# Block products of a feed-forward layer: who forms the weight sums' remainders, where two token sums are formed, and where two half products stand in the order

## The chip, the cores and the metric

One core of a Trainium2 chip. The metric is the device time of the kernel in microseconds (us), median of several runs.

## The reference

Two transformer layers over 560 tokens (512 prompt, 16 meta, 32 sample), width 1024: three mixing branches (latent attention, windowed attention, gated linear attention), then a feed-forward block of width 4096. The change lies in the feed-forward block alone:

```python
def _residual(x, mix, p):
    x = x + _rmsnorm(mix, p['g_post_mix'])
    f = jnp.square(jax.nn.relu(_rmsnorm(x, p['g_pre_mlp']) @ p['w_ff1'])) @ p['w_ff2']
    return x + _rmsnorm(f, p['g_post_mlp'])
```

## The kernel before

Activations lie with the width on the partitions and the 560 tokens in two halves of 280 on the free axis; each fp32 product is made of three fp32r products, of rounded parts ("hi") and remainders ("lo" = raw - hi), so every weight tile of 128x1024 is loaded, rounded on ScalarE and has its remainder formed on GpSimd before TensorE can use it. The second half of the first product (`ff1`, hidden tiles 16 to 31) is made in eight pairs of tiles per layer: a pair takes seven block products (Strassen-Winograd) instead of eight, 84 matmuls, on two weight tiles, three weight sums (s1, s2, s4; a fourth, s3, overwrites a block of the odd tile) and four token sums (t1 to t4, `t_sets`). The weight sums are formed on the vector engine, once the pair before has read the old ones, rounded on ScalarE, and their remainders formed on GpSimd ahead of the pair's two whole tiles. The token sums are formed once per layer, on the vector engine, while the second products `ff2 two` 8 to 11 run. Between two pairs stand two units of the second product (`ff2 two`: two output tiles from four hidden tiles, 48 matmuls each); between the last two pairs of a layer stands nothing, and after the last pair come `ff2` 24 to 31 (one output tile each, from eight hidden tiles), two of them in both halves of the tokens before the norm's interleaving begins. `run_order` sets TensorE's order, a plan made from it the other engines' order.

Of the kernel before, what the change touches and what calls it, by code (L numbers as in the profile page):

```python
# [25 lines left out]
P = 128  # L26
# [33 lines left out]
def plan_units():  # L60
# [30 lines left out]
HALF_GROUPS = range(2, 6)  # L91
KINDS = UNITS + [(kind, n) for n in STRASSEN for kind in ("ff1 even", "ff1 odd", "ff1 sums")] + [
    ("ff2 two", 4 * g + d) for g in HALF_GROUPS for d in range(4)]
# [3 lines left out]
def run_order():  # L97

    two = {g: [KIDX["ff2 two", 4 * g + d] for d in range(4)] for g in HALF_GROUPS}
    pair = [KIDX["ff1 sums", n] for n in STRASSEN]  # L100
    order = list(range(UIDX["ff2", 7] + 1))
    order += two[2] + pair[0:1]
    for i, g in enumerate((3, 4, 5)):
        order += two[g][0:2] + pair[2 * i + 1:2 * i + 2] + two[g][2:4] + pair[2 * i + 2:2 * i + 3]
    order += pair[7:8]
    return order + [UIDX["ff2", n] for n in range(24, 32)]
# [59 lines left out]
def build(nc, io, known):  # L166
    st = Steps(known)
    ctx = ExitStack()
    with ctx:
# [36 lines left out]
        def split_set(name, n, off):  # L206
# [10 lines left out]
                   at(f"t{i}_hi", [P, 4, HALF], F32R, r_oc + 4 * row * i + 2 * row)) for i in range(4)]  # L217
        by_k = lambda t: t.rearrange("p (k m) -> p k m", k=4)
# [207 lines left out]
        def program(block):  # L426
# [115 lines left out]
            def layer_plan(l):  # L542
# [102 lines left out]
                for u in RUN[next(dn):]:  # L645
                    kind, n = KINDS[u]
                    if u in V_MLP:
                        continue
                    if kind == "ff1 sums":
                        plan.append((l, ("strassen", u)))  # L650
                        continue
                    plan.append((l, ("half" if u in U_MIX + U_MLP else "dense", u) + ((0,) if u in U_MIX + U_MLP else ())))
                    if kind == "up_b":
                        plan.append((l, ("split_y", n)))
                    if (kind, n) == ("ff2", 7) or (kind == "ff2 two" and n in range(8, 11)):
                        plan.append((l, ("token sums", 0 if kind == "ff2" else n - 7)))
                    if u == U_MIX[-1]:
                        lap(l, "post_mix", "pre_mlp", (l, U_MIX), (l, V_MLP))
                        plan.append((l, ("pair", V_MLP[0:2], 1, None)))
                        plan.extend([(l, ("after", v, 1)) for v in V_MLP[0:2]] + [(l, ("free",))])  # L660
                        plan.extend([(l, ("half", v, 1)) for v in V_MLP[2:]])
# [40 lines left out]
            def slots_for(l, u):  # L702
                kind, n = KINDS[u]
                if kind.startswith("ff1 ") or kind == "ff2 two":
                    return [*BASE] if (kind, n) in (("ff2 two", 22), ("ff2 two", 23)) else [*MLP, SUMS] if n == ADJOINED[0] and kind != "ff2 two" else [*BASE, *MLP, SUMS]
                if kind in ("out", "ff1", "ff2"):
                    if kind == "out" or (kind == "ff1" and n < 8):
                        return [*MLP, *MIX] if u in U_MIX else [*BASE, *MIX] if u in V_MLP else [*BASE] if kind == "out" else [*BASE, *MLP]
                    if kind == "ff2" and n >= 24:
                        return [*MLP, *BASE, EDGE[3]] if u in U_MLP else [*BASE]  # L710
                    return [*BASE, *MLP]
                return [*EDGE, *BASE] if u < LAP + 2 else [*BASE]
# [14 lines left out]
            for l_ in range(DEPTH):  # L727
                for u in weights:
                    kind, n = KINDS[u]
                    if slot_of[l_, u] == SUMS:  # L730
                        guard_of[l_, u] = (l_, UIDX["ff1", KD - 1])
                    if kind in ("out", "ff1") and slot_of[l_, u] in [*MLP, *MIX]:
                        guard_of[l_, u] = (l_, UIDX["up_b", 6])
                    if slot_of[l_, u] in EDGE and (l_ > 0 or u > LAP + 2):
                        guard_of[l_, u] = (l_ if u > LAP + 2 else l_ - 1, KIDX["ff1 sums", STRASSEN[-1]])
# [5 lines left out]
            for l_, step in plan:  # L741
# [13 lines left out]
                if step == ("token sums", 1):  # L755
                    summed_for = l_
# [10 lines left out]
                while begun and split and most:  # L767
# [3 lines left out]
                    if KINDS[key[1]][0] == "ff1 sums":  # L771
                        n = KINDS[key[1]][1]
                        earlier = [slot_before[key[0], key[1] - i] for i in (1, 2)]
                        if summed_for < key[0] or n == ADJOINED[1] or (n > STRASSEN[0] and done_at[key[0], KIDX["ff1 sums", n - 2]] > now):
                            break
                        was = max(earlier, key=lambda c: done_at.get(c, 0))
                        was = was if was in done_at else None
                    if crossing and begun_at[key] - now > 5:
                        break
# [47 lines left out]
            def summed(u):  # L827

                kind, n = KINDS[u]
                if kind == "out":  # L830
                    return "post_mix", n
# [48 lines left out]
            def _(sp):  # L880
# [41 lines left out]
                for l, u in list(slot_of)[LAP:]:  # L922
# [3 lines left out]
                    if (l, u) in guard_of:  # L926
                        gl, gu = guard_of[l, u]
                        sp.wait_ge(pe_done, A("pe", f"dense {gu}", gl))
                    load(l, u)
# [33 lines left out]
            def _(pe):  # L963
# [69 lines left out]
                def strassen(u):  # L1033
                    n = KINDS[u][1]
                    for v in (u - 2, u - 1, u):
# [19 lines left out]
                    def token_sum(i):  # L1055
                        if n == STRASSEN[0]:
                            pe.wait_ge(act_done, A("act", f"t hi {i}"))
                            pe.wait_ge(dve_done, A("dve", f"t lo {i}"))
# [6 lines left out]
                    token_sum(0)  # L1065
                    product(s1, t1, mid, True, f"product 5 {u}")
# [430 lines left out]
            def _(act):  # L1497
# [33 lines left out]
                def token_sums(i):  # L1531
                    for j in ((0, 2), (1, 3), (), ())[i]:
                        act.wait_ge(dve_done, A("dve", f"t raw {j}"))
                        act.activation(t_sets[j][2][:, :, :], t_sets[j][0][:, :, :], ACT.Copy).then_inc(act_done, st.done("act", f"t hi {j}"))
# [9 lines left out]
                def evac(u, hfs):  # L1544
# [14 lines left out]
                    if kind == "ff2" and summed(u):  # L1559
                        for hf in hfs:  # L1560
                            act.wait_ge(dve_done, A("dve", f"evac {u} 0 {hf}"))
                            square(u, hf, facc[:, n - 24, H[hf]])
                    if evac_engine(kind) != "act":
# [48 lines left out]
                def square(u, hf, src):  # L1612

                    which, n = summed(u)
# [309 lines left out]
            def _(dve):  # L1924
# [22 lines left out]

                def token_sums(i):
                    raw = [t[0][:, :, :] for t in t_sets]
# [9 lines left out]
                    if i == 0:  # L1959
                        dve.wait_ge(pe_done, A("pe", f"dense {UIDX['ff2', KD - 1]}"))  # L1960
                        for j, a, b in ((0, (0, 1), (0, 0)), (2, (1, 1), (0, 1))):
                            link(dve.tensor_tensor(raw[j], part(h_hi, *a), part(h_hi, *b), ALU.subtract))
                            link(dve.tensor_tensor(raw[j], raw[j], part(h_lo, *a), ALU.add))
                            link(dve.tensor_tensor(raw[j], raw[j], part(h_lo, *b), ALU.subtract), f"t raw {j}")
                    if i == 1:
                        for j, a, t in ((1, (1, 1), 0), (3, (1, 0), 1)):
                            link(dve.tensor_tensor(raw[j], part(h_hi, *a), raw[t], ALU.subtract))
                            link(dve.tensor_tensor(raw[j], raw[j], part(h_lo, *a), ALU.add), f"t raw {j}")
                    if i == 2:
                        low(0)  # L1970
                        low(2)
                    if i == 3:
                        low(1)
                        low(3)

                def strassen(u):
# [28 lines left out]
                    dve.tensor_tensor(odd[:, H[0]], odd[:, H[0]], top, ALU.add).then_inc(dve_done, st.done("dve", f"evac {u} 1 0"))  # L2005

                def add_square(u, hf):
                    which, n = summed(u)
# [16 lines left out]
                def add_later(u, hf):  # L2025
                    add_waiting()
                    waiting.append((u, hf))

                def evac(u, outs, hfs):
# [6 lines left out]
                    for o in (range(outs_of(kind)[0]) if outs is None else outs):  # L2036
                        for hf in hfs:
# [51 lines left out]
                            elif kind == "ff2 two":  # L2089
                                g, m = n // 4, 2 * (n % 4) + o  # L2090
                                if hf == 0:
                                    last = f"evac {UIDX['ff2', m]} 0 1" if g == HALF_GROUPS[0] else f"evac {u - 4} {o} 1"
# [13 lines left out]
                            if summed(u):  # L2106
                                add_later(u, hf)
# [410 lines left out]
                for at_step, (l, step) in enumerate(order):  # L2518
# [12 lines left out]
                    elif step[0] == "w" and KINDS[step[1]][0] == "ff1 sums":  # L2531
                        if KINDS[step[1]][1] != ADJOINED[1]:
                            weight_sums(step[1])
                    elif step[0] == "strassen":
# [38 lines left out]
            def _(pool):  # L2573
# [4 lines left out]
                def w_lo(u):  # L2578
                    kind, n = KINDS[u]
                    if kind.startswith("ff1 "):  # L2580
                        pool.wait_ge(dve_done, A("dve", f"sum 2 {KIDX['ff1 sums', n]}"))
                    if kind == "ff1 sums":
                        for i, (raw, lo, hi) in enumerate(sums):
                            pool.wait_ge(act_done, A("act", f"w hi {u} {i}"))
                            pool.tensor_tensor(lo, raw, hi.bitcast(F32), ALU.subtract).then_inc(pool_done, st.done("pool", f"w lo {u}" if i == 2 else None))  # L2585
# [138 lines left out]
                for l, step in order:  # L2724
# [3 lines left out]
                    elif step[0] == "w" and (l, step[1]) not in on_dve:  # L2728
                        w_lo(step[1])
                    elif step[0] == "strassen":  # L2730
# [204 lines left out]
```

## Time and profile before

| what | us |
|---|---|
| time, median of 3 runs (lowest, highest) | 2297.72 (2296.68, 2297.78) |
| profiled execution, time and span | 2298.82, 2297.1 |
| busy: TensorE, vector engine, ScalarE, GpSimd | 2209.9, 1108.2, 1026.1, 1065.4 |
| layer 0, 860.00 to 887.00 (`ff2` 0 to 7): TensorE, vector engine busy | 27.00, 7.30 |
| layer 0, 887.00 to 915.00 (ahead of the first pair): TensorE, vector engine, GpSimd busy | 21.85, 27.66, 13.19 |
| layer 0, 965.00 to 990.00 (a middle pair and two `ff2 two`): the same three | 23.40, 11.36, 16.90 |
| layer 0, 1063.00 to 1083.00 (pair 6 and the time to pair 7): the same three | 11.16, 6.44, 9.10 |
| first pair of layer 0, 914.18 to 927.92 in the chain; of layer 1, 2050.42 to 2062.8 | 13.7; 12.4 |
| last pair of layer 1, in the chain | 13.41 |
| two remainders of token sums (128x1120, vector engine) from 902.25; two more from 908.34 | 4.74; 6.71 |
| a token operation of that size at 885.86, GpSimd idle | 1.32 |
| remainders of the weight sums on GpSimd before the last pair of layer 0, from 1076.50 and 1077.72 | 1.26 each |

Idle time of an engine counts only where TensorE waits for it; the chain of waits follows, backwards from the last instruction, what released each step. The granted clock was 1.00 in the stretches 860 to 887 and 965 to 990, 0.97 from 887 to 915 and 0.94 from 1063 to 1083; it was 0.90 from 915 to 940 and 0.84 from 1083 to 1097 us.

### The profile page before, as it was taken

The page shows a single profiled execution, that of the slowest core. Times are in us where ns is not written, and L with a number is a line of the kernel's source. Part 1 is how long each engine was busy: PE and PEld are TensorE (multiplying, and loading weights), DVE is VectorE, ACT ScalarE, POOL GpSimd, SP SyncE. Part 2 cuts the span into 40 slices and gives each one's busy share as a digit, 9 for nine tenths or more (in the row PEclk, how much of TensorE's full clock was granted, in tenths as well). Part 3 has the DMA queues.
Part 4 walks back from the last instruction along what each step waited for, and adds up shares of the span by engine and source line. Part 5 has one row for each costly group of instructions (what it writes and reads, how often), then busy time and mean ns, then how long its engine had stood idle before and what let it go on. Part 6 is the DMA issues. An engine that isn't in the chain of part 4 may idle for free.

```text
span 2297.1 us, 40739 instructions
## 1 busy us (share of the span) xinstructions
PE 2209.9 (96%) x16722; PEld 2111.4 (92%) x16722; DVE 1108.2 (48%) x2303; ACT 1026.1 (45%) x1939; POOL 1065.4 (46%) x830
## 2 busy tenths in 40 slices
PE   7999999999999998998999999999999999989987
PEld 7999988898999998997999998888999999989977
DVE  6677555525326106443576765455252270074434
ACT  4554434435555532343444554443355555333332
POOL 3333334445653654566423332344456626547652
PEclk9999999999999999999999999999999999999999
DMA  5122321122232222221321223111212412222221
GB/s 192 60 80 64 108 62 58 56 73 65 71 132 106 67 100 74 74 84 64 111 89 54 82 82 105 48 56 56 82 56 79 173 47 85 99 74 84 83 74 59
DMA packets 63992, 187.85 MB, mean 82 GB/s; under 512 B 8736, under 2 KB 17760, under 8 KB 63168
## 3 DMA queue, kind: packets, MB, share of 16 engines
q1 hardware_dynamic: 55584, 169.28, 22.3%
q10 hardware_dynamic: 8224, 15.97, 1.9%
q8 instruction: 133, 2.18, 0.4%
q14 instruction: 51, 0.42, 0.1%
HBM read 170.99 MB, written 10.89 MB: 79 GB/s over the span
## 4 chain that ended last, share of the span: by engine, by line
PE 80%; DVE 8%; POOL 5%; issue 3%; ACT 2%; DMA 1%; SPq 0%; DVEq 0%; ACTq 0%
PE dense L1027 38%; PE att L1027 19%; PE att L1051 5%; POOL wlo L2591 4%; PE dense L1051 2%; PE att L1381 1%; PE att L1291 1%; POOL h_lo L2585 1%; PE att L1311 1%; PE att L1148 1%; PE dense L1103 1%; DVE facc L2094 1%; PE att L1339 1%; PE att L1230 1%; PE att L1226 1%
## 5 line engine op out<-in xcount | busy, mean ns | idle before, releaser
L2591 POOL TENSOR_TENSOR wlo<-wraw,whi 128x1024 fp32r<-128x1024 f32 x245 | 591.4, 2429 | 418.5 <-ACT whi L1518 418.5
L1027 PE MATMUL dense<-h_hi,whi 128*128 128x280 f32 x1728 | 510.8, 296 | 2.4 <-DVE qr L2070 1.4
L1027 PE MATMUL dense<-h_lo,whi 128*128 128x280 f32 x1728 | 503.9, 292 | 0.0
L1027 PE MATMUL dense<-h_hi,wlo 128*128 128x280 f32 x1728 | 502.7, 291 | 0.0
L1518 ACT ACTIVATE whi<-wraw 128x1024 fp32r<-128x1024 f32 x302 | 310.8, 1049 | 109.6 <-DMA wraw<-in_w 108.1
L1027 PEld LDWEIGHTS dense<-h_hi,whi 128*128 128x128 f32 x1728 | 324.9, 188 | 14.1 <-issue 9.0
L1027 PEld LDWEIGHTS dense<-h_hi,wlo 128*128 128x128 f32 x1728 | 324.4, 188 | 0.7
L1027 PEld LDWEIGHTS dense<-h_lo,whi 128*128 128x128 f32 x1728 | 324.7, 188 | 0.0
L2596 POOL TENSOR_TENSOR hid_lo<-hid_raw,hid_hi 128x560 fp32r<-128x560 f32 (+1 forms) x76 | 95.3, 1259 | 254.2 <-ACT hid_hi L1538 183.0
L1027 PE MATMUL att<-hid_hi,whi 128*128 128x280 f32 x680 | 198.9, 293 | 8.7 <-DVE facc L2094 5.5
L1027 PE MATMUL att<-hid_lo,whi 128*128 128x280 f32 x680 | 197.9, 291 | 0.0
L1027 PE MATMUL att<-hid_hi,wlo 128*128 128x280 f32 x680 | 197.7, 291 | 0.0
L1027 PE MATMUL att<-h_hi,whi 128*128 128x280 f32 x672 | 197.1, 293 | 0.4 <-issue 0.4
L1027 PE MATMUL att<-h_lo,whi 128*128 128x280 f32 x672 | 195.7, 291 | 0.0
L1027 PE MATMUL att<-h_hi,wlo 128*128 128x280 f32 x672 | 195.4, 291 | 0.0
L1027 PEld LDWEIGHTS att<-hid_hi,whi 128*128 128x128 f32 x680 | 127.8, 188 | 10.1 <-DVE facc L2094 6.4
L1027 PEld LDWEIGHTS att<-h_hi,whi 128*128 128x128 f32 x672 | 126.3, 188 | 3.5 <-ACT sig L1557 1.6
L1027 PEld LDWEIGHTS att<-hid_hi,wlo 128*128 128x128 f32 x680 | 127.7, 188 | 0.1
L1027 PEld LDWEIGHTS att<-hid_lo,whi 128*128 128x128 f32 x680 | 127.8, 188 | 0.0
L1027 PEld LDWEIGHTS att<-h_hi,wlo 128*128 128x128 f32 x672 | 126.2, 188 | 0.3
L1027 PEld LDWEIGHTS att<-h_lo,whi 128*128 128x128 f32 x672 | 126.3, 188 | 0.0
L1527 ACT ACTIVATE hid_raw<-hid_raw 128x560 f32<-128x560 f32 x32 | 21.4, 670 | 207.7 <-DVE hid_raw L1990 192.7
(478 smaller groups left out, 5530.4 us busy)
## 6 DMA issues: line engine op xcount, KB each, us to landing
wraw<-in_w SPq DMA_DIRECT2D x270, 512.0 KB, 3.5
wraw<-in_w SPq DMA_DIRECT2D x64, 256.0 KB, 3.3
x_spill<-x ACTq DMA_DIRECT2D x2, 2240.0 KB, 6.9
x<-x_spill ACTq DMA_DIRECT2D x2, 2240.0 KB, 11.7
k_cat<-k_rope SPq DMA_DIRECT2D x16, 212.0 KB, 3.4
x<-in_x SPq DMA_DIRECT2D x4, 560.0 KB, 6.5
out_y_out<-x SPq DMA_DIRECT2D x4, 560.0 KB, 3.1
out_c_out<-ckv SPq DMA_DIRECT2D x2, 560.0 KB, 5.6
```

Source lines behind the costliest of these rows:

```text
L1027: mm = pe.matmul(bank(u, o, hf)[0:m, :], keys, b[:, k, H[hf]], start=(k == 0 and i == 0), stop=(k == kt - 1 and i == 2))
L1051: mm = pe.matmul(bank(u, *at_), w[a][:, k, :], x[b][:, k, :], start=(first and k == 0 and i == 0), stop=(k == 3 and i == 2), skip_group_ch ...
L1103: mm = pe.matmul(bank(u, 0, hf)[0:m, :], a[:, k, 0:m], b[:, k, H[hf]], start=(k == 0 and i == 0), stop=(k == KD - 1 and i == 2))
L1148: mm = pe.matmul(ps[:, PAIR_BANK[i], c0:c0 + 128], keys[:, c], late[:, c], start=(n_ == 1 and b == 0), stop=True, skip_group_check=True)
L1226: pe.matmul(dst, vtok[:, sb, 128 * vt:128 * vt + 128], amat[:, a:a + n], start=first, stop=False, skip_group_check=True)
L1230: mm = pe.matmul(dst, state[:, STATE_IN[sb], 128 * vt:128 * vt + 128], qe[:, a:a + n], start=False, stop=True, skip_group_check=True)
L1291: mm = pe.matmul(ps[0:n, pair + i, 0:512], src[:, k, a:a + n], wuv[:, k, :], start=(k == 0), stop=(k == KL - 1))
L1311: mm = pe.matmul(ps[:, S0 + a, 0:META + 128 * (i + 1)], q_cat[:, h, 128 * i:128 * i + 128], k_cat[:, h, K_META:K_FRAME + 128 * (i + 1)], s ...
L1339: pe.transpose(ps[:, T0 + a, 128 * kt:128 * kt + 128], pb[:, a, c0:c0 + 128], c_("ident"))
L1518: act.activation(whi[slot][:, :], wraw[slot][:, :], ACT.Copy).then_inc(act_done, st.done("act", f"w hi {u}"))
L2591: pool.tensor_tensor(wlo[slot][:, :], wraw[slot][:, :], whi[slot][:, :].bitcast(F32), ALU.subtract).then_inc(pool_done, st.done("pool", f" ...
L2596: pool.tensor_tensor(lo, raw, hi.bitcast(F32), ALU.subtract).then_inc(pool_done, st.done("pool", name))
```

## The change

Three things. The remainders of s1, s2 and s4 are formed on the vector engine (`sum_lows`) right behind the sums, and for the last pair behind the evacuation of the pair before; GpSimd goes straight to the whole tiles, and TensorE asks for the sums' remainders only ahead of its third block product. The token sums t1 and t3 are formed one operation at a time during `ff2` 0 to 5, in space of the norm's buffer, which until then a weight slot could use from `ff1` 7 on; t4's sum and remainder go to GpSimd. Of `ff2` 24 and 25 the first halves of the sum (`ff2 two` 24, hidden tiles 24 to 27) stand between the last two pairs, and the second halves (`ff2 two` 28, hidden tiles 28 to 31) behind the last. The weight slots that a unit may use are changed with it. The number of matmuls stays.

```diff
@@ -89,8 +89,9 @@
 HALF_GROUPS = range(2, 6)
+LAST_TWO = (24, 28)
 KINDS = UNITS + [(kind, n) for n in STRASSEN for kind in ("ff1 even", "ff1 odd", "ff1 sums")] + [
-    ("ff2 two", 4 * g + d) for g in HALF_GROUPS for d in range(4)]
+    ("ff2 two", 4 * g + d) for g in HALF_GROUPS for d in range(4)] + [("ff2 two", n) for n in LAST_TWO]
 KIDX = {u: n for n, u in enumerate(KINDS)}
@@ -102,8 +103,8 @@
         order += two[g][0:2] + pair[2 * i + 1:2 * i + 2] + two[g][2:4] + pair[2 * i + 2:2 * i + 3]
-    order += pair[7:8]
-    return order + [UIDX["ff2", n] for n in range(24, 32)]
+    order += [KIDX["ff2 two", LAST_TWO[0]], pair[7], KIDX["ff2 two", LAST_TWO[1]]]
+    return order + [UIDX["ff2", n] for n in range(26, 32)]
 
@@ -215,6 +216,8 @@
                    at(f"t{i}_hi", [P, 4, HALF], F32R, r_oc + 4 * row * i + 2 * row)) for i in range(4)]
+        t_raw = {0: at("t0_early", [P, 4, HALF], F32, work + 24 * row + 2 * 8192), 1: t_sets[1][0],
+                 2: at("t2_early", [P, 4, HALF], F32, work + 26 * row + 2 * 8192), 3: t_sets[3][0]}
         by_k = lambda t: t.rearrange("p (k m) -> p k m", k=4)
@@ -652,8 +655,10 @@
                         plan.append((l, ("split_y", n)))
-                    if (kind, n) == ("ff2", 7) or (kind == "ff2 two" and n in range(8, 11)):
-                        plan.append((l, ("token sums", 0 if kind == "ff2" else n - 7)))
+                    if kind == "ff2" and n in (0, 1, 2, 3, 4, 5, 7):
+                        plan.append((l, ("token sums", min(n, 6))))
+                    if kind == "ff2 two" and n in range(8, 11):
+                        plan.append((l, ("token sums", n - 1)))
                     if u == U_MIX[-1]:
@@ -702,12 +707,12 @@
                 if kind.startswith("ff1 ") or kind == "ff2 two":
-                    return [*BASE] if (kind, n) in (("ff2 two", 22), ("ff2 two", 23)) else [*MLP, SUMS] if n == ADJOINED[0] and kind != "ff2 two" else [*BASE, *MLP, SUMS]
+                    return [*BASE, *MLP] if kind == "ff2 two" and n < 12 else [*BASE, *MLP, SUMS]
                 if kind in ("out", "ff1", "ff2"):
                     if kind == "out" or (kind == "ff1" and n < 8):
                         return [*MLP, *MIX] if u in U_MIX else [*BASE, *MIX] if u in V_MLP else [*BASE] if kind == "out" else [*BASE, *MLP]
                     if kind == "ff2" and n >= 24:
-                        return [*MLP, *BASE, EDGE[3]] if u in U_MLP else [*BASE]
+                        return [*MLP, *BASE] if u == U_MLP[0] else [*MLP, *BASE, EDGE[3]] if u in U_MLP else [*BASE]
                     return [*BASE, *MLP]
@@ -728,7 +733,7 @@
                     if slot_of[l_, u] == SUMS:
-                        guard_of[l_, u] = (l_, UIDX["ff1", KD - 1])
+                        guard_of[l_, u] = (l_, KIDX["ff2 two", 8])
                     if kind in ("out", "ff1") and slot_of[l_, u] in [*MLP, *MIX]:
...
@@ -824,9 +830,11 @@
 
-            def summed(u):
+            def summed(u, o=0):
 
                 kind, n = KINDS[u]
+                if (kind, n) == ("ff2 two", LAST_TWO[1]):
+                    return "post_mlp", o
                 if kind == "out":
@@ -926,6 +934,8 @@
                         sp.wait_ge(pe_done, A("pe", f"dense {gu}", gl))
+                    if slot_of[l, u] == SUMS:
+                        sp.wait_ge(dve_done, A("dve", "t lo 2", l))
                     load(l, u)
@@ -1032,7 +1042,7 @@
                     n = KINDS[u][1]
-                    for v in (u - 2, u - 1, u):
+                    for v in (u - 2, u - 1):
                         pe.wait_ge(act_done, A("act", f"w hi {v}"))
@@ -1055,7 +1065,10 @@
                             pe.wait_ge(act_done, A("act", f"t hi {i}"))
-                            pe.wait_ge(dve_done, A("dve", f"t lo {i}"))
+                            if i == 3:
+                                pe.wait_ge(pool_done, A("pool", "t lo 3"))
+                            else:
+                                pe.wait_ge(dve_done, A("dve", f"t lo {i}"))
 
@@ -1063,6 +1076,7 @@
                     token_sum(0)
+                    pe.wait_ge(dve_done, A("dve", f"w lo {u}"))
                     product(s1, t1, mid, True, f"product 5 {u}")
@@ -1529,9 +1543,14 @@
                 def token_sums(i):
-                    for j in ((0, 2), (1, 3), (), ())[i]:
-                        act.wait_ge(dve_done, A("dve", f"t raw {j}"))
-                        act.activation(t_sets[j][2][:, :, :], t_sets[j][0][:, :, :], ACT.Copy).then_inc(act_done, st.done("act", f"t hi {j}"))
+                    if i == 6:
+                        act.wait_ge(pe_done, A("pe", f"dense {UIDX['ff2', KD - 1]}"))
+                    for j in {6: (0, 2), 7: (1,), 9: (3,)}.get(i, ()):
+                        if j == 3:
+                            act.wait_ge(pool_done, A("pool", "t raw 3"))
+                        else:
+                            act.wait_ge(dve_done, A("dve", f"t raw {j}"))
+                        act.activation(t_sets[j][2][:, :, :], t_raw[j][:, :, :], ACT.Copy).then_inc(act_done, st.done("act", f"t hi {j}"))
 
...
@@ -1945,8 +1969,13 @@
 
+                def sum_lows(u):
+                    for i, (raw, lo, hi) in enumerate(sums):
+                        dve.wait_ge(act_done, A("act", f"w hi {u} {i}"))
+                        dve.tensor_tensor(lo, raw, hi.bitcast(F32), ALU.subtract).then_inc(dve_done, st.done("dve", f"w lo {u}" if i == 2 else None))
+
                 def token_sums(i):
-                    raw = [t[0][:, :, :] for t in t_sets]
+                    raw = {j: t[:, :, :] for j, t in t_raw.items()}
 
@@ -1957,21 +1986,25 @@
                     if i == 0:
+                        dve.wait_ge(pe_done, A("pe", f"dense {UIDX['ff1', KD - 1]}"))
+                    if i < 6:
+                        j, a, b = ((0, (0, 1), (0, 0)), (2, (1, 1), (0, 1)))[i // 3]
+                        if i % 3 == 0:
+                            link(dve.tensor_tensor(raw[j], part(h_hi, *a), part(h_hi, *b), ALU.subtract))
+                        elif i % 3 == 1:
+                            link(dve.tensor_tensor(raw[j], raw[j], part(h_lo, *a), ALU.add))
+                        else:
+                            link(dve.tensor_tensor(raw[j], raw[j], part(h_lo, *b), ALU.subtract), f"t raw {j}")
+                    if i == 6:
                         dve.wait_ge(pe_done, A("pe", f"dense {UIDX['ff2', KD - 1]}"))
-                        for j, a, b in ((0, (0, 1), (0, 0)), (2, (1, 1), (0, 1))):
-                            link(dve.tensor_tensor(raw[j], part(h_hi, *a), part(h_hi, *b), ALU.subtract))
-                            link(dve.tensor_tensor(raw[j], raw[j], part(h_lo, *a), ALU.add))
-                            link(dve.tensor_tensor(raw[j], raw[j], part(h_lo, *b), ALU.subtract), f"t raw {j}")
-                    if i == 1:
-                        for j, a, t in ((1, (1, 1), 0), (3, (1, 0), 1)):
-                            link(dve.tensor_tensor(raw[j], part(h_hi, *a), raw[t], ALU.subtract))
-                            link(dve.tensor_tensor(raw[j], raw[j], part(h_lo, *a), ALU.add), f"t raw {j}")
-                    if i == 2:
+                        link(dve.tensor_tensor(raw[1], part(h_hi, 1, 1), raw[0], ALU.subtract))
+                        link(dve.tensor_tensor(raw[1], raw[1], part(h_lo, 1, 1), ALU.add), "t raw 1")
+                    if i == 7:
                         low(0)
                         low(2)
-                    if i == 3:
+                    if i == 8:
+                        dve.wait_ge(pool_done, A("pool", "t raw 3"))
                         low(1)
-                        low(3)
 
@@ -2003,9 +2036,11 @@
                     dve.tensor_tensor(odd[:, H[0]], odd[:, H[0]], top, ALU.add).then_inc(dve_done, st.done("dve", f"evac {u} 1 0"))
-
-                def add_square(u, hf):
-                    which, n = summed(u)
+                    if n == ADJOINED[0]:
+                        sum_lows(KIDX["ff1 sums", ADJOINED[1]])
+
+                def add_square(u, hf, o=0):
+                    which, n = summed(u, o)
                     i = SQ_ORDER.index((n, hf))
...
@@ -2531,6 +2566,7 @@
                             weight_sums(step[1])
+                            sum_lows(step[1])
                     elif step[0] == "strassen":
@@ -2577,12 +2613,7 @@
                     kind, n = KINDS[u]
-                    if kind.startswith("ff1 "):
-                        pool.wait_ge(dve_done, A("dve", f"sum 2 {KIDX['ff1 sums', n]}"))
                     if kind == "ff1 sums":
-                        for i, (raw, lo, hi) in enumerate(sums):
-                            pool.wait_ge(act_done, A("act", f"w hi {u} {i}"))
-                            pool.tensor_tensor(lo, raw, hi.bitcast(F32), ALU.subtract).then_inc(pool_done, st.done("pool", f"w lo {u}" if i == 2 else None))
                         return
@@ -2727,6 +2758,15 @@
                         w_lo(step[1])
+                    elif step[0] == "token sums":
+                        raw, lo, hi = (t[:, :, :] for t in t_sets[3])
+                        if step[1] == 7:
+                            pool.wait_ge(dve_done, A("dve", "t raw 1"))
+                            link(pool.tensor_tensor(raw, h_hi[:, 4:8, H[0]].bitcast(F32), t_sets[1][0][:, :, :], ALU.subtract))
+                            pool.tensor_tensor(raw, raw, h_lo[:, 4:8, H[0]].bitcast(F32), ALU.add).then_inc(pool_done, st.done("pool", "t raw 3"))
+                        if step[1] == 9:
+                            pool.wait_ge(act_done, A("act", "t hi 3"))
+                            pool.tensor_tensor(lo, raw, hi.bitcast(F32), ALU.subtract).then_inc(pool_done, st.done("pool", "t lo 3"))
                     elif step[0] == "strassen":
...
```

## Rows read from the trace of the kernel before

**Rows 1.** The waits of TensorE: us in total, times, longest us.
```profile
PE att L1051 <- POOL wlo L2591: 33.7, 12, 8.6
...
PE att L1027 <- DVE facc L2094: 5.5, 4, 2.3
PE dense L1051 <- POOL wlo L2591: 4.8, 4, 1.2
...
PE att L1027 <- POOL hid_lo L2596: 3.2, 2, 1.6
```

**Rows 2.** The chain of waits, layer 0: start us, us, what.
```profile
966.06 11.07 PE att L1051 x84
...
1078.99 4.62 POOL wlo L2591 x2
...
1083.91 12.61 PE att L1051 x84
...
1101.45 6.16 PE dense L1027 x48
```

More of the change, by code:

```diff
@@ L754, in program @@
                     held = step[0] == "hold"
-                if step == ("token sums", 1):
+                if step == ("token sums", 6):
                     summed_for = l_
@@ L777, in program @@
                         was = was if was in done_at else None
+                        g_ = next((guard_of[key[0], key[1] - i] for i in (1, 2) if (key[0], key[1] - i) in guard_of), None)
                     if crossing and begun_at[key] - now > 5:
@@ L1562, in evac @@
                             square(u, hf, facc[:, n - 24, H[hf]])
+                    if kind == "ff2 two" and summed(u):
+                        for o in range(2):
+                            for hf in hfs:
+                                act.wait_ge(dve_done, A("dve", f"evac {u} {o} {hf}"))
+                                square(u, hf, facc[:, o, H[hf]], o)
                     if evac_engine(kind) != "act":
@@ L1610, in after_evac, with square @@
                                    (act_done, A("act", f"hid {n}" + end)), f"hid hi {n}" + end)
-                def square(u, hf, src):
-                    which, n = summed(u)
+                def square(u, hf, src, o=0):
+                    which, n = summed(u, o)
                     i = SQ_ORDER.index((n, hf))
@@ L2005, in strassen @@
                     dve.tensor_tensor(odd[:, H[0]], odd[:, H[0]], top, ALU.add).then_inc(dve_done, st.done("dve", f"evac {u} 1 0"))
-                def add_square(u, hf):
-                    which, n = summed(u)
+                    if n == ADJOINED[0]:
+                        sum_lows(KIDX["ff1 sums", ADJOINED[1]])
+                def add_square(u, hf, o=0):
+                    which, n = summed(u, o)
                     i = SQ_ORDER.index((n, hf))
@@ L2023, in add_waiting, with add_later @@
                         add_square(*waiting.pop())
-                def add_later(u, hf):
+                def add_later(u, hf, o=0):
                     add_waiting()
-                    waiting.append((u, hf))
+                    waiting.append((u, hf, o))
                 def evac(u, outs, hfs):
@@ L2091, in evac @@
                                 if hf == 0:
-                                    last = f"evac {UIDX['ff2', m]} 0 1" if g == HALF_GROUPS[0] else f"evac {u - 4} {o} 1"
+                                    last = f"evac {UIDX['ff2', m]} 0 1" if g == HALF_GROUPS[0] else f"evac {KIDX['ff2 two', n - 4]} {o} 1"
                                     dve.wait_ge(dve_done, A("dve", last))
@@ L2106, in evac @@
                             if summed(u):
-                                add_later(u, hf)
+                                add_later(u, hf, o)
                     for o in range(outs_of(kind)[0] if outs != [0] else 0):
```

## The prediction

> In the second feed-forward stage TensorE sets the time, and its losses lie at the sixteen block-product pairs: it waits 33.7 + 4.8 = 38.5 us for GpSimd's weight remainders, up to 8.6 us at a time, and 5.5 us elsewhere while the vector engine, filled with token sums, has not emptied a bank [rows 1]. After the two long waits of a layer the granted clock also falls: the last pair of layer 0 takes 12.61 us where an undisturbed one takes 11.07 [rows 2], that of layer 1 13.41, and the first pairs take 13.7 and 12.4.
>
> The change takes the three sum remainders off GpSimd's queue ahead of each pair (about 1.26 us each when undisturbed), so the two whole-tile remainders, 4.62 us [rows 2], start some 3 us sooner. Between pairs the wait is only about 1 us, so it should vanish. Ahead of the first pair the vector engine loses four token operations of 1.3 us or more and the six early ones move where it is 7.3 us busy in 27. Ahead of the last pair a product of 6.16 us [rows 2] moves into a hole of 8.6 us, and the shorter chain covers the rest.
>
> Sum: idle 38.5 + 5.5 = 44 us back; clock 2.7 + 1.3 us for the first pairs and 1.5 + 2.3 for the last, 8 us. Against it: what follows the last pair now has two or three of its four key tiles ready instead of seven of eight, so its wait of 1.6 us per layer [rows 1] grows to about 3.2, 3 us in all; and I keep 6 us for waits that don't close because both engines slow each other there. Net 44 + 8 - 3 - 6 = 43 us.
>
> The strongest way to the other side: vector engine and GpSimd work side by side in each gap and slow as they do ahead of the first pair (3.35 us for a remainder that takes 1.33 alone), the sums' remainders come late for the third product of each pair by 3 us, and the clock stays low after it; then it ends near 2305 us.
>
> I expect 2255 us, between 2246 and 2267. Faster by over 0.2%: 0.95; within 0.2%: 0.02; slower: 0.03.

## The result, and the profile after

| | before | changed |
|---|---|---|
| time, median (lowest, highest), us | 2297.62 (2296.68, 2297.78) | 2270.03 (2267.09, 2271.99) |
| ratio, 95% interval | | 0.988 (0.9863, 0.9897) |
| profiled execution: time, span, us | 2298.82, 2297.1 | 2269.92, 2268.2 |
| busy: TensorE, vector engine, ScalarE, GpSimd, us | 2209.9, 1108.2, 1026.1, 1065.4 | 2207.9, 1165.3, 1025.0, 1022.9 |

Faster by 27.6 us; 43 were forecast, with 2246 us as the low end of the range and 2267 as the high one.

A bank below is one of the six pieces of PSUM that TensorE writes its sums into; to empty or evacuate it, the vector engine copies it or adds it to a sum in SBUF (`facc`), and only then can TensorE write there again. The waits of TensorE in the changed kernel, whole run (us in total, times, longest us); they answer to [rows 1]:

```profile
PE att L1037 <- DVE facc L2129: 6.6, 2, 3.4
PE att L1037 <- POOL hid_lo L2627: 5.8, 4, 2.5
...
PE att L1037 <- ACT whi L1532: 2.9, 2, 1.5
...
PE dense L1061 <- POOL wlo L2622: 2.0, 2, 1.0
```

The waits for weight remainders (L2622, L2591 before) are down from 38.5 to 2.0 us. The wait for an emptied bank (`facc`) has not gone: it was 5.5 us and is 6.6, now in one piece per layer. The waits for the last two hidden tiles' remainders (`hid_lo`) have grown from 3.2 to 5.8 us, and 2.9 us for rounded weights are new.

The chain of waits of the changed kernel ahead of the first pair of layer 0 (start us, us, what):

```profile
894.75 1.24 PE att L1037 x10
895.99 4.45 DMA wraw<-in_w
900.53 0.70 DVE s_raw L1967
...
905.08 0.52 DVE t_lo L1985
905.60 2.81 issue
908.41 0.44 DVE facc L2129
908.90 4.67 PE att L1037 x24
913.57 1.55 PE att L1061 x12
```

and the vector engine's own instructions there, in order of time (start us, us, line, operation, what it waited for):

```profile
890.53 5.01 DVE L1985 TENSOR_TENSOR t_lo<-t_early,t_hi 128x1120 fp32r<-128x1120 f32 x2
...
896.54 0.43 DVE L2129 TENSOR_TENSOR facc<-facc,att 128x280 f32<-128x280 f32 x1
900.53 0.69 DVE L1967 TENSOR_TENSOR s_raw<-wraw 128x512 f32<-128x512 f32 x1 [3.56 <-DMA wraw<-in_w]
...
905.00 3.48 DVE L1985 TENSOR_TENSOR t_lo<-t_raw,t_hi 128x1120 fp32r<-128x1120 f32 x1
908.41 1.14 DVE L2129 TENSOR_TENSOR facc<-facc,att 128x280 f32<-128x280 f32 x3
```

TensorE does not wait for the pair's own weights here, but ahead of them. The vector engine finishes the remainders of t1 and t3 at 895.5 us; only then is the load of the first pair's even tile issued, because its slot lies in the norm's buffer, where those sums stand. The tile takes 4.45 us to land. The engine stands idle in front of the pair's weight sums for 3.56 us of it, and the evacuations of what TensorE makes meanwhile stand behind them in its queue: first the sums, then their remainders, then one token remainder of 3.48 us. TensorE has filled its six banks by 905.6 and waits 3.4 us, and the 24 matmuls behind take 4.67 us (5.90 in layer 1) instead of 3.08.

Behind the last pair of layer 0 the chain reads:

```profile
1071.92 0.25 issue
1072.16 1.77 PE dense L1061 x12
...
1083.30 0.46 DVE hid_raw L2038
1083.85 0.68 ACT hid_raw L1541
...
1085.99 1.37 POOL hid_lo L2627
1087.37 0.14 issue
1087.50 3.70 PE att L1037 x27
```

The last pair started 11.75 us earlier than in [rows 2] (1083.91) with a product of 6.2 us already behind it, and its 84 matmuls take 11.04 us instead of 12.61, without the half clock. The chain from its end to the last remainder is as long as before.

Where the 29.8 us lie can be read by counting matmuls: both kernels run 16,722, so the start of the n-th, from the first, is set against the n-th of the other kernel, in the one profiled execution of each (us, negative is earlier). The half product that now stands ahead of the last pair comes, by this count, where the pair's own matmuls stood.

| stretch | layer 0 | layer 1 |
|---|---|---|
| up to the end of the first pair | -4.4 | -2.1 |
| six middle holes | -6.8 | -6.8 |
| the hole between the last two pairs | -10.4 | -11.2 |
| the last pair and behind it, to the norm | +4.5 | +6.0 |
| crossing into the next layer | +1.5 | |

(-0.1 us in the rest; the time up to the first matmul gave back 0.9 us, which makes the 28.9 us between the two spans. The medians lie 27.6 us apart.)

### The profile page after: what moved, and what is told of

It is laid out like the page before. It is cut to its first block, busy times and chain, and to the rows that moved or that the text cites. A ratio compares the mean times of both kernels' runs of the same rounds, so it can differ in the third digit from the quotient of the medians.

```text
span 2268.2 us, 40754 instructions
## 1 busy us (share of the span) xinstructions
PE 2207.9 (97%) x16722; PEld 2109.3 (93%) x16722; DVE 1165.3 (51%) x2353; ACT 1025.0 (45%) x1939; POOL 1022.9 (45%) x788
## 4 chain that ended last, share of the span: by engine, by line
PE 86%; DVE 7%; ACT 3%; issue 2%; POOL 1%; DMA 1%; SPq 0%; DVEq 0%; ACTq 0%; POOLq 0%
PE dense L1037 39%; PE att L1037 23%; PE att L1061 4%; PE dense L1061 3%; PE att L1395 1%; PE att L1305 1%; PE dense L1117 1%; PE att L1325 1%; PE att L1162 1%; DVE h_raw L2211 1%; PE att L1353 1%; PE att L1244 1%; PE att L1240 1%; PE att L1470 1%; POOL wlo L2622 1%
## 5 line engine op out<-in xcount | busy, mean ns | idle before, releaser
L2622 POOL TENSOR_TENSOR wlo<-wraw,whi 128x1024 fp32r<-128x1024 f32 x245 | 604.4, 2481 | 491.1 <-ACT whi L1532 491.1
L1037 PEld LDWEIGHTS dense<-h_hi,whi 128*128 128x128 f32 x1712 | 321.9, 188 | 16.4 <-issue 9.7
L1037 PE MATMUL att<-hid_hi,whi 128*128 128x280 f32 x704 | 209.4, 297 | 15.7 <-DVE facc L2129 6.6
L1037 PE MATMUL att<-hid_hi,wlo 128*128 128x280 f32 x704 | 207.1, 294 | 0.0
L1037 PE MATMUL att<-hid_lo,whi 128*128 128x280 f32 x704 | 207.1, 294 | 0.0
L1037 PE MATMUL att<-h_hi,whi 128*128 128x280 f32 x688 | 201.7, 293 | 0.0
L1037 PE MATMUL att<-h_lo,whi 128*128 128x280 f32 x688 | 200.4, 291 | 0.0
L1037 PEld LDWEIGHTS att<-hid_hi,whi 128*128 128x128 f32 x704 | 134.7, 191 | 19.2 <-DVE facc L2129 9.2
L1037 PEld LDWEIGHTS att<-hid_hi,wlo 128*128 128x128 f32 x704 | 134.7, 191 | 0.1
L1037 PEld LDWEIGHTS att<-hid_lo,whi 128*128 128x128 f32 x704 | 134.7, 191 | 0.0
L2079 DVE SCALAR_TENSOR_TENSOR sig<-dense,sig 128x280 f32<-128x280 f32 x70 | 31.5, 450 | 166.7 <-ACT sig L1574 157.6
## 6 DMA issues: line engine op xcount, KB each, us to landing
x<-x_spill ACTq DMA_DIRECT2D x2, 2240.0 KB, 12.2
```

The source lines that it names most:

```text
L1037: mm = pe.matmul(bank(u, o, hf)[0:m, :], keys, b[:, k, H[hf]], start=(k == 0 and i == 0), stop=(k == kt - 1 and i == 2))
L2079: ins = dve.scalar_tensor_tensor(s, src, 0.0, s, ALU.min, ALU.subtract)
L2622: pool.tensor_tensor(wlo[slot][:, :], wraw[slot][:, :], whi[slot][:, :].bitcast(F32), ALU.subtract).then_inc(pool_done, st.done("pool", f" ...
```

## The experiments

Six kernels, each the changed kernel with one thing altered. The kernel before was timed again beside them: 2297.15 us beside the first three and the one without the early token sums, 2298.34 us beside the other two. Gains by matmul count are again from one profiled execution each, so they differ by a few us from differences of medians.

### The first pair's load off the norm's buffer

```diff
-                    return [*BASE, *MLP] if kind == "ff2 two" and n < 12 else [*BASE, *MLP, SUMS]
+                    return [*BASE, *MLP] if (kind == "ff2 two" and n < 12) or (kind != "ff2 two" and n == STRASSEN[0]) else [*BASE, *MLP, SUMS]
```

> The changed kernel, but the two weight tiles of a layer's first pair may not use the slot in the norm's buffer, so that their load doesn't wait for the remainder of t3. Theory A (the late load: the vector engine stands at the pair's weight sums until the tile has landed, and the emptying of banks queues behind it): the stall of 3.4 us per layer ahead of the first pair goes, and with it the matmuls at half clock behind it (1.6 us in layer 0, 2.8 us in layer 1), so 8 to 11 us less than the changed kernel's 2270, 2259 to 2262 us. Theory B (the vector engine is simply too full there, and slowed by GpSimd beside it: 5.01 us for two remainders, 3.48 us for one): most of the stall stays, 2267 us or more.

Measured: 2260.6 us (2258.61 to 2261.36), ratio to the kernel before 0.984 (0.9825 to 0.9855). The vector engine in this run, same place:

```profile
890.36 4.88 DVE L1985 TENSOR_TENSOR t_lo<-t_early,t_hi 128x1120 fp32r<-128x1120 f32 x2
...
896.58 0.68 DVE L1967 TENSOR_TENSOR s_raw<-wraw 128x512 f32<-128x512 f32 x1
...
901.03 3.53 DVE L1985 TENSOR_TENSOR t_lo<-t_raw,t_hi 128x1120 fp32r<-128x1120 f32 x1
904.48 1.15 DVE L2129 TENSOR_TENSOR facc<-facc,att 128x280 f32<-128x280 f32 x3
```

The remainders are as slow as before (4.88 and 3.53 us), but the sums start at 896.58 with no wait, the evacuation comes at 904.48, and TensorE does not wait. The stretch gains 9.3 us in layer 0 and 8.3 in layer 1 over the kernel before, against 4.4 and 2.1. Theory A; a full vector engine alone did not make the stall. By this count the first pairs gain 11.1 us more than in the changed kernel, and 2.5 of that go again behind the last pairs, where the 27 matmuls behind the same wait took 5.10 and 6.31 us in this execution, at a granted clock of 0.72 and 0.57, instead of 3.70 and 5.23.

### Another order of key tiles behind the last pair

```diff
+                        for ks in (range(0, 3), range(3, 4)):
+                            for o, hf in four:
+                                for k in ks:
...
+                                    for i, (a, b) in enumerate(((hi_w, hi_x), (lo_w, hi_x), (hi_w, lo_x))):
+                                        mm = pe.matmul(bank(u, o, hf)[0:m, :], a[:, o, k, :], b[:, k, H[hf]],
```

> The changed kernel, but the unit behind the last pair goes through its key tiles 0 to 2 for all four of its banks before it goes through key tile 3. Theory A (its wait of 2.5 to 2.9 us comes from having only the first key tiles ready, and the half clock behind it in layer 1 from the wait): 36 matmuls, 4.6 us, cover the 4.2 us until the last hidden tile's remainder is there, and 2.5 us in layer 0 and 4 us in layer 1 go: 2263 to 2265 us. Theory B (the wait only moves to the next unit, whose weights are rounded on ScalarE behind this unit's squares): 2268 to 2271 us.

Measured: 2261.08 us (2259.8 to 2261.68), ratio 0.9843 (0.9828 to 0.9858). Its chain behind the last pair of layer 0:

```profile
1081.71 1.40 POOL hid_lo L2645
1083.25 2.96 PE att L1033 x21
1086.20 1.16 PE dense L1033 x9
1087.37 0.40 PE att L1033 x3
```

TensorE waits 0.4 us there, for the remainder of the last hidden tile but one, instead of 2.9 for both; the last tile's is ready when it is asked for. The stretch behind the hole now gives back 1.9 us per layer instead of 4.5 and 6.0. The wait of 1.5 us for the next unit's rounded weights is unchanged, so it is neither hidden by this nor made longer. Theory A, and 2 us better than expected. Not all of the 9.0 us is the edit's: by count 6.7 us lie behind the last pairs, where it was made; 1.2 us lie in the first pair's stretch of layer 1 and 1.0 us ahead of the first matmul, where nothing was edited.

### Without the half product between the last pairs

```diff
-    order += [KIDX["ff2 two", LAST_TWO[0]], pair[7], KIDX["ff2 two", LAST_TWO[1]]]
-    return order + [UIDX["ff2", n] for n in range(26, 32)]
+    order += pair[7:8]
+    return order + [UIDX["ff2", n] for n in range(24, 32)]
...
-                    return [*BASE, *MLP] if kind == "ff2 two" and n < 12 else [*BASE, *MLP, SUMS]
+                    return [*BASE, *MLP] if (kind == "ff2 two" and (n < 12 or n in (22, 23))) or (kind != "ff2 two" and n in ADJOINED) else [*BASE, *MLP, SUMS]
...
-                        return [*MLP, *BASE] if u == U_MLP[0] else [*MLP, *BASE, EDGE[3]] if u in U_MLP else [*BASE]
+                        return [*MLP, *BASE, EDGE[3]] if u in U_MLP else [*BASE, *MLP]
```

> The changed kernel with the third part undone: nothing between the last two pairs of a layer, and two whole units behind the last pair. Theory A (the half product fills a hole that is larger than what the other half costs behind the pair): the hole opens again to about 7 us with 1.6 to 2.4 us of half clock in the last pair, against 3.4 + 1.7 us that the tail gives back, 1.5 us more in layer 0: 3 to 5 us per layer slower, 2276 to 2280 us. Theory B (the tail returns all that the hole gives): 2268 to 2272 us.

Measured: 2287.71 us (2286.41 to 2289.24), ratio 0.996 (0.9945 to 0.9975): 17.7 us slower than the changed kernel, where 6 to 10 were expected. Part of it is not the half product. With the weight slots laid out as in this run the weights of the last pair but one were prepared a unit later, and TensorE waited for them too (waits of TensorE, 2150 to 2300 us):

```profile
PE att L1061 <- ACT whi L1532: 7.1, 1, 7.1
PE att L1061 <- POOL wlo L2622: 3.6, 1, 3.6
```

The second line is that wait. The run doesn't price the third part; the next one was made for it.

### The same, with the last pair but one prepared early

The cut shows the line against the run above.

```diff
-                    return [*BASE, *MLP] if (kind == "ff2 two" and (n < 12 or n in (22, 23))) or (kind != "ff2 two" and n in ADJOINED) else [*BASE, *MLP, SUMS]
+                    return [*BASE, *MLP] if kind == "ff2 two" and n < 12 else [SUMS] if (kind, n) == ("ff2 two", 21) else [*BASE, *MLP, SUMS]
```

> As the run with the third part undone, but unit ff2 two 21 has its weights in the slot in the norm's buffer, so that the last pair but one has both its tiles split as early as in the changed kernel. Theory A (of the 17.7 us that the other run lost, what came from its wait of 3.6 us at that pair in each layer, and the half clock behind, was no part of the third change): 7 to 10 us less than 2287.7, 2278 to 2281 us, so the third part is worth 8 to 11 us. Theory B (it only shifts the waiting to the last pair): 2284 us or more.

Measured: 2275.5 us (2274.65 to 2276.58), ratio 0.9903 (0.9888 to 0.9917). The wait of 3.6 us is gone; what waits at the last pairs (whole run, first line of TensorE's waits) is only

```profile
PE att L1061 <- ACT whi L1532: 14.2, 2, 7.1
```

and its chain has the last pair of layer 0 at 13.48 us instead of 11.04:

```profile
1069.60 0.95 ACT whi L1532
...
1070.75 13.48 PE att L1061 x84
```

The time lies below both ranges. Theory B falls, since the wait did not move to the last pair, and theory A holds but for the size: the placement fault cost 12.2 us of the 17.7, and the third part is worth 5.5 us, less than either run had expected. That is not far above the scatter: the intervals of the two ratios overlap (0.9863 to 0.9897 and 0.9888 to 0.9917), though the times themselves do not, and the matmul count gives 5.6. Hole, last pair and tail together gain 0.6 and 2.1 us over the kernel before without it, 5.9 and 5.2 with it, of which 1.5 go again at the crossing.

### Without the early token sums

The second part undone: the token sums in the places and on the engine of the kernel before, `guard_of` of the slot back at `ff1` 7, and

```diff
-                    if kind == "ff2" and n in (0, 1, 2, 3, 4, 5, 7):
-                        plan.append((l, ("token sums", min(n, 6))))
-                    if kind == "ff2 two" and n in range(8, 11):
-                        plan.append((l, ("token sums", n - 1)))
+                    if (kind, n) == ("ff2", 7) or (kind == "ff2 two" and n in range(8, 11)):
+                        plan.append((l, ("token sums", 0 if kind == "ff2" else n - 7)))
```

> The changed kernel with the second part undone: all token sums on the vector engine behind ff2 7, in their old places, and the slot in the norm's buffer free from the start. Theory A (ahead of the first pair the sums' remainders leaving GpSimd's queue, 1.6 + 2.4 + 2.4 us there, are what counts, and the token part brings little because of the late load it causes): the same within 5 us or faster, 2264 to 2271 us. Theory B (the early token sums brought the gain at the first pair, 4.4 us in layer 0 and 2.2 us in layer 1): 2276 us or more.

Measured: 2277.96 us (2275.74 to 2278.51), ratio 0.9918 (0.9901 to 0.9934), 7.9 us slower than the changed kernel. The vector engine ahead of the first pair:

```profile
902.43 0.69 DVE L1963 TENSOR_TENSOR h_lo<-h_raw,h_lo 128x512 fp32r<-128x512 f32 x1
903.03 6.88 DVE L1973 TENSOR_TENSOR t_lo<-t_raw,t_hi 128x1120 fp32r<-128x1120 f32 x2
909.83 1.14 DVE L2113 TENSOR_TENSOR facc<-facc,att 128x280 f32<-128x280 f32 x3
...
911.25 5.47 DVE L1973 TENSOR_TENSOR t_lo<-t_raw,t_hi 128x1120 fp32r<-128x1120 f32 x2
```

Theory A falls, and B holds. The wait for GpSimd does go from the first pair, but TensorE then waits for an emptied bank instead, 13.4 us in the run with 6.3 the longest (5.5 and 2.3 before), because two remainders, 6.88 us together, stand ahead of the evacuation. Up to the end of the first pair layer 0 keeps 0.9 us of gain (0.7 of it from ahead of the feed-forward layer) and layer 1 loses 1.2. Here, unlike in the run with the load moved, the vector engine's own work is the limit.

### Without the sums' remainders on the vector engine

```diff
-                            sum_lows(step[1])
...
+                        for i, (raw, lo, hi) in enumerate(sums):
+                            pool.wait_ge(act_done, A("act", f"w hi {u} {i}"))
+                            pool.tensor_tensor(lo, raw, hi.bitcast(F32), ALU.subtract).then_inc(pool_done, st.done("pool", f"w lo {u}" if i == 2 else None))
                         return
```

(and TensorE asks for them ahead of the pair, as before)

> The changed kernel with the first part undone: the remainders of the three weight sums are formed on GpSimd ahead of the pair's two whole tiles, and TensorE asks for them before the pair. Theory A (their leaving GpSimd's queue is what closed the holes between pairs and lets the half product and the token sums pay): 1.1 us comes back at each of twelve middle pairs, 4 to 5 us at each last pair, 2 to 3 us at each first, so 24 to 29 us slower than 2270: 2292 to 2298 us. Theory B (the half product and the early token sums brought most of the 27.6 us by themselves): 2277 to 2284 us, only the middle pairs' share coming back.

Measured: 2290.73 us (2289.87 to 2293.11), ratio 0.9967 (0.9955 to 0.998), 20.7 us slower than the changed kernel. The waits of TensorE in this run:

```profile
PE att L1061 <- POOL wlo L2623: 16.8, 10, 3.6
...
PE dense L1061 <- POOL wlo L2623: 9.9, 6, 2.6
```

26.7 us for weight remainders are back, where the changed kernel has 2.0. By matmul count the middle holes gain nothing at all (0.1 us in layer 0, 0.0 in layer 1, against 6.8 each), and the last pair and what is behind it give back 9.0 and 8.9 us instead of 4.5 and 6.0. Theory A, a little under its range: the first pairs lose 2.2 and 0.7 us. The profiled execution was the slowest of the six, 2.4 us above their median, so the count gives a loss of 23.7 us where the medians give 20.7.

## Why the prediction was wrong

The kernel got 27.6 us faster, 2297.6 to 2270.0 us, and the main cause is the one that was forecast: with the three weight sums' remainders put back on GpSimd alone the kernel took 2290.7 us, so that part brings 20.7 of the 27.6 us. TensorE's wait for weight remainders fell from 38.5 to 2.0 us with it and is 26.7 without. The direction was right, and the size was not: 2255 us was forecast, with at most 2267.

The forecast was one sum. Split by the waits of the kernel before that it was added up from, it reads as follows, beside the gain found when each matmul's start is set against the same matmul's (both kernels run 16,722) in one profiled execution of each, whose spans lie 28.9 us apart:

| step | forecast, us | found, us |
|---|---|---|
| first pairs: waits for remainders 6.9, for a bank 5.5, half clock (TensorE at 1.2 instead of 2.4 GHz) 4.0 | 16.4 | 6.5 |
| twelve middle holes of 1.2 | 14.4 | 13.6 |
| holes between the last two pairs, 17.2, and the half clock behind, 3.8 | 21.0 | 21.6 |
| behind the half product that fills the hole | -3 | -10.5 |
| crossing into layer 1 | 0 | -1.5 |
| kept back for waits that don't close | -6 | |

**The middle holes and the last hole** came as forecast: the middle ones lost 1.13 us each of a wait of 1.2. The last pair took 11.04 us in layer 0 instead of 12.61 once no long wait stood ahead of it.

**The first pairs are the step that failed.** The forecast said that with token work moved earlier the wait ahead of the first pair closes, and that the vector engine then empties the banks in time. The first half is so; the second is not. It counted the work taken from that engine (four token operations, where the change takes three away besides the six that move) and not what the moved sums occupy. They stand in the norm's buffer, where one of the first pair's weight tiles is to be loaded. In layer 0 the load now starts when the remainder of the third token sum (t3) is done, at 895.99 us, and lands 4.45 us later; the vector engine stands before the pair's weight sums for 3.56 us, the evacuations queue behind it, and TensorE waits 3.4 us per layer and then makes 24 matmuls in 4.67 and 5.90 us instead of 3.1. With the first pair's tiles kept out of that slot, and nothing else altered, the kernel took 2260.6 us, 9.4 less; the first pairs then gain 17.6 us instead of 6.5, a little more than the forecast had asked of them. This alone puts the time within the range.

The obvious other reading, that vector engine and GpSimd slow each other there, is true as a fact and not enough to cause this stall: in the run with the load moved two token remainders still took 4.88 us (a single one takes 1.31 alone) and the third 3.53, and TensorE did not wait. Where all four token sums stay in this stretch it does become the cause: with the token part undone the kernel took 2278.0 us, and the waits of 6.9 us for GpSimd and 5.5 for banks turned into 13.4 us of waits for banks, behind remainders that take 3.4 us each. So the token part was needed (7.9 us), and its own side effect ate more than half of what it could give.

What makes those durations shows most plainly ahead of the last pair, on the vector engine of the changed kernel, while GpSimd makes two whole remainders:

```profile
1066.16 0.69 DVE L1975 TENSOR_TENSOR s_lo<-s_raw,s_hi 128x512 fp32r<-128x512 f32 x1
1066.77 2.89 DVE L1975 TENSOR_TENSOR s_lo<-s_raw,h_hi 128x512 fp32r<-128x512 f32 x1
1069.58 2.88 DVE L1975 TENSOR_TENSOR h_lo<-h_raw,h_lo 128x512 fp32r<-128x512 f32 x1
```

The same operation takes 0.69 us or 2.89: 0.69 plus 2.2, about one GpSimd remainder (2.31 alone). GpSimd's two took 5.72 instead of 4.62, 0.55 us more each. These durations fit two engines that take turns, a whole instruction at a time. The Trainium skill, page "SBUF — State Buffer", section "SBUF: two separate sides", says this of a port pair that they share: it is "an exclusive lock, not a bandwidth split", for a vector operation with two SBUF inputs too. The trace agrees, with 2.89 against 0.69 us.

**What follows the last pair** was mis-sized, the second large term. The forecast had the wait for the last hidden tiles growing from 1.6 to about 3.2 us per layer; it is 2.9, which was right. Left out were three things. The last pair still waits 1.0 us per layer for its remainders; GpSimd's two whole tiles took 1.1 us longer there beside the vector engine, which would account for it, but no run took this apart. The next unit's weights cost 1.5 us per layer, because ScalarE rounds them only behind the four squares of the half product (it starts them at 1093.68 us, right behind the square at 1093.34). And in layer 1 the half clock followed the wait: its 27 matmuls took 5.23 us instead of 3.70. That layer 0 escaped it was luck: behind the same wait it came in seven of eight cases over four kernels. (The other 1.4 us are gaps of some 0.2 us around these waits.) With the half product's key tiles taken in the order in which they become ready the wait fell to 0.4 us and the kernel took 2261.1 us, 9.0 less, of which 6.7 lie in this stretch by matmul count. This alone puts the time within the range too.

**The half product's own worth** was overrated with it: the forecast let it fill a hole of 8.6 us in each layer. Without it, and with all else prepared as early as in the changed kernel, the kernel took 2275.5 us: the hole is 7.1 us and the last pair of layer 0 takes 13.48 us, but nothing is lost behind it, so the part is worth 5.5 us, not far above the scatter of the runs. A first attempt at this took 2287.7 us, since it also delayed the weights of the pair before by one unit (3.6 us of wait per layer, 12.2 us in all): the layout of slots around such a change weighs more than the change.

**The forecast of a slower kernel** had the engines' contention make the remainders late for the third product of each pair. The middle holes gained 13.6 us; it did not happen there, and TensorE's waits show none for the sums' remainders at any pair.

**The crossing into layer 1** was put at nothing and cost 1.5 us. It is one wait of TensorE, up to 1183.57 us, for the vector engine to copy out a bank. That engine's instructions there:

```profile
1175.99 0.45 DVE L2105 COPY ckv<-dense 128x280 f32<-128x280 f32 x1 [2.50 <-PE dense L1037]
1178.25 1.48 DVE L1956 TENSOR_TENSOR wlo<-wraw,whi 128x1024 fp32r<-128x1024 f32 x1 [1.81 <-ACT whi L1532]
...
1182.99 0.79 DVE L2105 COPY ckv<-dense 128x280 f32<-128x280 f32 x2
```

Between two copies it now waits 1.81 us for a rounded weight and forms its remainder. In the kernel before it forms that one behind the copies, two remainders in one go (2.35 us from 1198.71), and TensorE does not wait. The wait is there, 1.4 to 1.5 us, in each run that has both the early token sums and the half product, and in none that lacks either. Why the remainder has changed its place in the order no run took apart, so that much stays open.

The three parts do not add up (20.7, 7.9 and 5.5 us, each taken away alone, make 34.1, not 27.6). That each closes a wait that otherwise hides behind another's would explain it; no run with two parts taken away tests it.

## What to carry to other kernels

When work is moved earlier into borrowed memory, follow that memory as well as the engine: who was to be loaded there, when the load now starts, and which in-order queue stands waiting for it while others need its next instruction. Here that cost 9.4 us, about as much again as the move had brought.

Half a unit pulled into a hole leaves the other half where data come ready one tile at a time; take the keys that are ready for all banks first. And count each small addition to an engine that stands between a unit's end and the next unit's weights.

An experiment that undoes a part must keep everything else as early as it was; look at its waits before its time is taken as the price of the part (17.7 us against 5.5 here).

## What the runs showed of the hardware

A vector remainder of 128x512 with both inputs in SBUF took 0.69 us alone and 2.89 beside GpSimd's whole-tile remainders, and a token remainder of 128x1120 took 1.31 and 3.48. The loss is 2.2 us both times, about one GpSimd instruction, whatever the vector instruction's own length, so short vector operations lose most in proportion.

A wait of 2.5 us, with 3 matmuls and a wait of 0.4 us ahead of it, brought the half clock in seven of eight cases. It stands behind the last pair of each layer in four kernels. The 27 matmuls behind it took 3.70 us in layer 0 of the changed kernel and 5.23 in layer 1, 5.10 and 6.31 with the first pair's load moved, 5.00 and 5.25 without the early token sums, and 5.24 twice with the sums' remainders on GpSimd. So the changed kernel's layer 0 was the lucky one. The granted clock of the stretches around it in the changed kernel (columns: stretch, its length, busy us and instructions of TensorE, its weight loads, vector engine, ScalarE, GpSimd, then granted clock, DMA share, GB/s) reads:

```profile
1083.00:1088.00 5.00, 2.08 (x15) 1.69 (x14) 0.45 (x1) 2.01 (x3) 2.60 (x2) 1.00 0.71 237
...
2203.00:2215.00 12.00, 9.08 (x57) 8.69 (x56) 2.59 (x6) 4.32 (x8) 2.75 (x2) 0.86 0.47 175
```

1.00 in layer 0 and 0.86, a part of the stretch at 1.2 GHz, in layer 1. A forecast that takes the clock behind such a wait from one row can be off by 1.5 us and more. The longer waits, of 7.1 and 8.6 us ahead of a last pair, brought it every time: the 84 matmuls behind took between 12.6 and 13.6 us instead of 11.0.
